# Ten constant products on TensorE ahead of the transposes of the residual

**Profiler page.** How to read it: one execution, slowest core, us unless ns; L and a number is a source line. 1 busy time by engine, 2 the same in 40 slices (tenths; PEclk the granted TensorE clock), 3 DMA queues, 4 the chain that set the end, 5 groups by cost and what they waited for, 6 DMA issues and landing times.

```text
span 466.5 us, 15411 instructions; the slowest of 8 cores (458.4 to 466.5 us)
## 1 busy us (share of the span) xinstructions
PE 430.3 (92%) x6590; PEld 371.6 (80%) x6590; DVE 321.2 (69%) x501; ACT 239.1 (51%) x416; POOL 162.9 (35%) x181
## 2 busy tenths in 40 slices
PE   6999999999989978989889888999999799999993
PEld 5787888888879967878778777888887588888882
DVE  1864745545996746757667666776379899999993
ACT  4941000001434355655565555648726588787871
POOL 3827885322575331735355353542101000000000
PEclk9799999999998989999999999999999899999997
DMA  7979113111238630000000000010053999999911
GB/s 216 331 178 321 38 45 92 45 45 46 64 118 231 193 123 5 3 4 5 4 4 5 4 4 4 4 49 4 3 159 127 284 304 333 342 328 299 354 42 45
DMA packets 16050, 56.06 MB, mean 120 GB/s; under 512 B 2160, under 2 KB 2160, under 8 KB 15984
## 3 DMA queue, kind: packets, MB, share of 16 engines
q1 hardware_dynamic: 15984, 55.09, 37.6%
HBM read 54.56 MB, written 0.52 MB: 118 GB/s over the span
## 4 chain that ended last, share of the span: by engine, by line
PE 66%; issue 25%; DVE 6%; DMA 1%; ACT 1%; POOL 1%; POOLq 0%; SPq 0%; DVEq 0%; ACTq 0%
PE bank L1583 24%; PE bank L1530 16%; PE bank L1507 5%; PE bank L1535 4%; PE bank L1502 4%; PE bank L1840 2%; PE bank L1830 2%; PE bank L1819 2%; PE bank L1853 2%; DVE w_lo L1190 1%; DMA w_raw<-in_w_units 1%; PE bank L1805 1%; DVE zo L1162 1%; PE bank L1680 1%; DVE wu_lo L1172 1%
## 5 line engine op out<-in xcount | busy, mean ns | idle before, releaser
L1190 DVE TENSOR_TENSOR w_lo<-w_raw,w_hi 128x1024 fp32r<-128x1024 f32 x72 | 85.6, 1221 | 5.2 <-ACT w_hi L610 2.0
L610 ACT ACTIVATE w_hi<-w_raw 128x1024 fp32r<-128x1024 f32 x72 | 75.5, 1061 | 16.6 <-PE bank L1913 12.9
L610 ACT ACTIVATE wu_hi<-w_raw 128x1024 fp32r<-128x1024 f32 x20 | 20.8, 1056 | 88.9 <-PE bank L1530 58.9
L909 POOL TENSOR_TENSOR wu_lo<-w_raw,wu_hi 128x512 fp32r<-128x512 f32 (+1 forms) x20 | 43.5, 2175 | 58.0 <-ACT wu_hi L610 57.8
L610 ACT ACTIVATE GX<-bank 128x512 f32<-128x512 f32 (+1 forms) x80 | 39.9, 548 | 26.9 <-PE bank L1583 26.9
L1190 DVE TENSOR_TENSOR ET<-bank,level 128x256 f32<-128x256 f32 x80 | 30.2, 419 | 28.7 <-PE bank L1583 28.7
L968 POOL TENSOR_TENSOR ss<-ss,neg_half 128x1 f32<-128x1 f32 (+1 forms) x3 | 2.8, 928 | 111.6 <-DVE ss L1486 93.5
L1583 PE MATMUL bank<-GX,ET 64*64 64x128 f32 (+1 forms) x1024 | 35.2, 265 | 4.3 <-issue 4.2
L1530 PE MATMUL bank<-h_hi,wu_hi 128*128 128x512 f32 x112 | 34.9, 393 | 0.0
L1530 PE MATMUL bank<-h_lo,wu_hi 128*128 128x512 f32 x112 | 34.5, 389 | 0.0
L1530 PE MATMUL bank<-h_hi,wu_lo 128*128 128x512 f32 x112 | 34.5, 389 | 0.0
(11 more groups left out here) (236 smaller groups left out, 1064.7 us busy)
## 6 DMA issues: line engine op xcount, KB each, us to landing
w_raw<-in_w_rest SPq DMA_DIRECT2D x72, 512.0 KB, 8.7
w_raw<-in_w_units SPq DMA_DIRECT2D x20, 512.0 KB, 12.0
xs<-in_x_t SPq DMA_DIRECT2D x8, 512.0 KB, 11.7
x<-in_x_own SPq DMA_DIRECT2D x1, 512.0 KB, 3.3
gf_s<-in_g_final SPq DMA_DIRECT2D x1, 512.0 KB, 6.2
out<-y_out SPq DMA_DIRECT2D x2, 256.0 KB, 2.2
w2a_s<-in_w2a SPq DMA_DIRECT2D x1, 256.0 KB, 15.8
g_s<-in_g SPq DMA_DIRECT2D x1, 256.0 KB, 16.0
```

The costliest lines, as they stand in the source:

```text
L610: return nc.scalar.activation(o, i, f, **kw)
L909: G.tensor_tensor(flat(wu_lo[n % UNIT_RING][:])[:, c], w_raw[n % RAW][:, c], flat(wu_hi[n % UNIT_RING][:])[:, c].bitcast(F32), ALU.subtrac ...
L1190: return V.tensor_tensor(o, a, b, op)
```

**Timings so far.**

- time, median of 3: 464.31 us
- time of the profiled execution: 468.26 us
- span of its slowest core (core 0): 466.5 us
- spans of cores 1 to 7: 461.5, 462.5, 462.6, 465.0, 458.4, 461.5, 466.0 us
- mean granted TensorE clock, cores 0, 5, 7: 0.976, 0.990, 0.969
- TensorE products busy on core 0: 430.3 us, 92% of the span
- VectorE, ScalarE, GpSimd busy on core 0: 69%, 51%, 35%

**Computes.**

```python
def reference(x, ...):                       # x: 1 x 1024 x 1024, float32
    h = rms_norm(x, attn_norm_g[l])
    z = h @ w_in[l]
    attn_out = sliding_window_attention(...)
    rwkv_out = rwkv7_time_mix(...)
    x = x + jnp.concatenate([attn_out, rwkv_out], axis=-1) @ w_out[l]
    h = rms_norm(x, mlp_norm_g[l])
    x = x + jnp.square(jax.nn.relu(h @ w_up[l])) @ w_down[l]    # 1024 -> 4096 -> 1024
    return rms_norm(x, final_norm_g)
```

**Modification.** Between the waits behind the last out piece and the transposes of the residual, TensorE runs ten more products of the 128x128 tile of ones with itself, into columns 0 to 127 of bank 4 (RU_BANKS[0]). Nothing reads what they write. They wait for nothing of the residual.

```diff
 WARM = 15
+RESIDUAL_FILL = 10
...
                         for b in (2, 3, 7):
                             wait_read(pe, *BANK_USES[b][-1])
                         need("Uown", 4)
+                        for _ in range(RESIDUAL_FILL):
+                            M(ps[RU_BANKS[0]][:, 0:P], ones[:], ones[:], start=True, stop=True)
                         residual_T()
```

**Effect.** The kernel needs nearly the same time, 0.49% less.

The changed kernel took 463.08 us (median of 13 runs; the lowest is 461.95), the kernel before 465.77 us in its 13 runs beside it. The ratio of the two is 0.9951, with a 95% interval of 0.9933 to 0.9968: faster by 0.49%, or 2.3 us (1.5 to 3.1) of 464.3.

The account below looks back on a forecast made before the run. TensorE, back to back behind the gap, was taken to pace the slowest core to the end. The products cost nothing and the full clock saves 1.4 to 1.8 us, giving 462.7 us, between 461.6 and 464.3.

Parts of the forecast that it names:

- the products fit in the gap: Between last out product and transposes: ten products take 2.0 to 2.2 us, end some 0.2 us before the residual is ready.
- the gap was the reason of the fall: Behind the idle gap the clock falls to 0.50; filling it should save 1.4 us on core 0, 2.3 on core 7.
- The size: Gain over executions, set by the slowest core from the transposes to the end: 1.4 to 1.8 us.
- the wait of one microsecond ahead of the up products might still bring the clock down: Idle of about one us ahead of the up products stays and may lower the clock now and then; no size given.
- VectorE and the weight stream stay just ahead of TensorE: Behind the transposes: VectorE (1.22 us a split) and the weight stream stay just ahead of 1.37 us a piece.
- The way to end slower: In the gap: ten products at early warm-up pace take 4 us, overrun by 1.6 us, giving 465.9 us; slower 0.09.

**Why the prediction was right, and where it was short.**

**The cause.** The kernel became faster because TensorE no longer stands still for 2.4 us between the last out product and the transposes of the residual, so that its granted clock no longer falls to 0.50 (1.2 GHz instead of 2.4) there. That made the kernel faster by 0.49%, or 2.3 us (1.5 to 3.1). From the start of the transposes to the end the kernel before took 102.4 to 103.8 us on 15 of 16 cores of two profiles, each with such a fall, and 101.1 us on the one without; with the ten products it took 101.1 to 101.3 us on all eight cores, with no fall. The means are 103.0 and 101.1 us. The Trainium skill's page "TensorE: Matmul & The Clock Gate" says under "HAM oscillation — how this bites in real kernels" that a wait of TensorE that is long enough throttles it again and the work behind it starts at the lower clock. The traces agree that work behind the wait ran at the lower clock: up products in pairs took 1.05 to 1.22 us there instead of 0.62 to 0.74. They differ in the moment: on 10 of the 15 cores that fell the first work behind the wait, the transposes, still began at the full clock, and the fall came up to 2.3 us behind their start.

**That the products fit in the gap** held. Forecast were 2.0 to 2.2 us for ten, from the late pace of the same products in the loop at the kernel's start. Their twenty instructions take 2.39 us to the end of the last, and where twenty products ran back to back the next instruction started 4.47 us behind the first, or 0.22 us a product; the transposes start no later against the last out product than before (2.97 us against 3.04). The gap's length is VectorE's, which has splits to finish before it adds the residual. With twenty products the transposes came 1.96 us later, and the mean span of the cores was level with that of the kernel before.

**That the gap was the reason of the fall** held, in more than one way. Five products, which leave 1.2 us idle, kept the clock up on six of eight cores. No products at all, but VectorE adding the residual before one more split, which shortens the wait to 1.3 us, kept it on seven of eight. Ten products placed behind the transposes, where they fill nothing of the gap, left a fall on four of eight cores, cost 1.1 us in their place and gave the mean span of the kernel before. But the gap is not the whole reason: that placement, and four products in the same place, which left three falls of eight, had fewer falls than the 15 of 16 of the kernel before, though the gap was as long.

**The size** was the weakest term. Forecast were 1.4 to 1.8 us on the slowest core; measured were 2.3 us (1.5 to 3.1). The forecast took its lower figure from one slowest core, which had one of the short falls: 102.45 - 101.07 = 1.4 us. The second profile of the kernel before shows that this was a mild sample: six of its eight cores took 103.3 to 103.7 us, falls that began within about a microsecond of the transposes' start and lasted 6 to 7 us, and cost 2.2 to 2.6 us each. The mean price over 16 cores is 103.0 - 101.1 = 1.9 us, which lies within the measured interval. That the slowest core pays more than the mean is plausible, since a long fall helps to make a core the slowest, but it was only argued. That the predicted 462.7 us came so near to the 463.08 is in part luck: the gain was forecast too small, and the kernel before took 465.77 us beside the changed one, 1.5 us more than the 464.31 from which the forecast set out.

**That the wait of one microsecond ahead of the up products might still bring the clock down** did not show with the gap filled: with ten or twenty products none of 16 cores fell there. The worry had a ground all the same. Where 1.2 to 1.3 us of the gap were left, 3 of 16 cores fell, each 2.2 to 2.6 us behind the start of the transposes, at about the end of that wait; and with four products in the wait and the whole gap empty, no fall began later than 1.3 us.

**That VectorE and the weight stream stay just ahead of TensorE**, so that the time won is not lost to a new wait, held: behind the transposes TensorE waited once up to the last piece, 0.8 us for h_hi (0.9 before).

**The way to end slower** that was named, products at half pace, 4 us for ten, that overrun the gap by 1.6 us, did not occur. The clock falls late: at the end of the last out product every core still has 1.00, and the products start at once. Placed behind the transposes the same products did run slow on the cores that had fallen, 3.81 us for ten instead of 2.40.

**What to carry to other kernels.**

Where TensorE waits for a few microseconds and paces the kernel behind the wait, read the granted clock for some microseconds after it, on every core: the price stands in the work behind the gap, and not in the gap. Constant products that end just before the awaited data is ready cost nothing; count them from the instruction's pace in the same trace, and put them in the gap and not behind it, since each that overruns costs its full 0.22 us. Look first whether another order on the engine that sets the wait shortens the gap. Here VectorE, adding the residual before one more split, gave 1.1 us by the shorter gap and kept the clock up on seven of eight cores, without any added work; the mean span of the cores was 2.5 us lower (standard error of the difference 0.6). By these figures it is no worse than the ten products, whose mean gain is 1.9 us; the two were not compared directly, nor run together.

The kernel has other places where the clock falls at a wait of TensorE or just behind it. With the ten products one core was still granted 0.76 on average from 139 to 146 us, with a wait of 1.2 us at its start, and 0.62 from 167 to 176 us, with one of 2.5 us. Whether filling these would pay was not tried.

**What the runs showed of the hardware.**

A fall does not begin at a fixed place. With the kernel before, in two profiles, it began from half a microsecond ahead of the start of the transposes to 2.3 us behind it, so up to 4.7 us after TensorE had gone idle, when it was at work again. Those that began within 1 us of the start of the transposes lasted 6 to 7 us, the later ones 3 to 4.

What TensorE does behind a gap seems to count with it. With the gap of 2.4 us left empty and products placed behind the transposes, 7 of 16 cores fell, against 15 of 16 without products; and the seven falls, all begun between 0.4 us ahead of and 1.3 us behind the start of the transposes, lasted 3 to 4 us, where falls begun within 1 us lasted 6 to 7 without the products. Why one core falls and the next, with the same code, does not, stays open: the spread would fit a clock that is set at moments not tied to the kernel's own time, but no run here shows that.
